# One attention step moved ahead of the weight split, and the meetings around the odd attention replaced by counted waits

### Which function is being tuned?

```python
# even layer: the keys and values of nsa_attention are compressed by a small network
hid = jax.nn.silu(jnp.einsum('bcgf,fh->bcgh', blk, w1))   # 4096 -> 256, for keys and for values
# even layer, at the same time in the kernel: differential attention, 4 heads
a = p[:, :, 0] - lam * p[:, :, 1]
o = jnp.einsum('bhts,bshd->bthd', a, v)
# odd layer: sparse attention, 12 heads on 4 key heads, keys chosen by an index score
y_c = dsa_attention(c_q, c_k, c_v, i_q, i_k, i_w, pos, qk_gain)
y_m = memory_attention(...)
y = jnp.concatenate([y_c * jax.nn.silu(c_z), y_m * jax.nn.silu(m_z)], axis=-1)
x = x + jnp.einsum('bsc,cd->bsd', y, w_out[i])
```

### What was edited?

VectorE runs the side step of a compression slot ahead of the low split of that slot (and within the step the attention ahead of `block`); ScalarE does both hidden activations at the last slot. Around the odd attention the meetings go: TensorE waits for counters, the gating by `silu(c_z)` is folded into the scaling of each unit (kind `silued`), ScalarE loads the exponential's table ahead of the transposes, and its five DMA issues become side steps of the output product that follows.

```diff
-        lambda t, h: Y[:, t, h * DH:(h + 2) * DH], mask=mask2, causal_keys=True))
+        lambda t, h: Y[:, t, h * DH:(h + 2) * DH], mask=mask2, causal_keys=True, kind="silued",
+        gate=lambda t, h: [C_PROJ[:, t, 3664 + (h + i) * DH:3664 + (h + i + 1) * DH] for i in range(2)]))
...
# TensorE
+            if name == "y1b":
+                pe.wait_ge(o_used, plan["ac"].first + 6 + 2 * pair + 2)
...
             for _ in range(ahead):
                 turn_pair(rows)
+            if after:
+                attended(after)
...
-        st.meet()
+        st.take()
         turn(plan["cq"])
         turn(plan["ck"])
-        st.meet()
+        turned(plan["ck"])
+        pe.wait_ge(evac_dve, g_out[1].dve0 + 4)
         attend(plan["ac"])
-        st.meet()
-        out_part(g_out[1], 1, rows="y1b", ahead=2, turning=("x2", (5, 9, 10)))
+        out_part(g_out[1], 1, rows="y1b", ahead=2, turning=("x2", (5, 9, 10)), after=plan["ac"])
...
# ScalarE
             ahead(4 * cmp_first + m, m == 7)
-            if m == 5:
+            if m == 7:
                 hidden(0)
-            if m == 7:
                 hidden(1)
             st.side(side, 4 * cmp_first + m)
...
-        st.meet()
+        act.activation(sm(144), sm(145), ACT.Exp)
         turn(plan["cq"])
         turn(plan["ck"])
-        st.meet()
         attend(plan["ac"])
-        st.meet()
-        load(WPOOL.rearrange("p (g c) e -> p g c e", g=4), ...
-        load(POOLM, ...
...
-        out_part(g_out[1], 1, rows="y1b", fore=2, turning=("x2", (5, 9, 10)))
+        out_part(g_out[1], 1, rows="y1b", fore=2, turning=("x2", (5, 9, 10)), side=pool_loads())
...
# VectorE
+                    elif u["kind"] == "silued":
+                        for i in range(2):
+                            e = dve.scalar_tensor_tensor(out=u["dst"][:, i * P:(i + 1) * P], in0=o[:, i],
+                                                         scalar=sm(RINV + c + i), in1=u["gate"][i],
+                                                         op0=ALU.mult, op1=ALU.mult)
                     else:
                         e = dve.tensor_tensor(hv(u["dst"], 2), o,
...
             for m in range(2, 8):
+                next(steps)
                 block(m)
-                next(steps)
...
             yield from heads
+            st.hand()
...
+        settle()
         for n in range(4 * cmp_first, 4 * cmp_first + 8):
+            st.side(side, n)
             ahead(n, n == 4 * cmp_first + 7)
-            st.side(side, n)
...
-        st.meet()
         turn(plan["cq"])
         turn(plan["ck"])
-        st.meet()
         attend(plan["ac"])
-        gate_by(Y[:, :, 0:1536], C_PROJ[:, :, 3664:5200])
-        st.meet()
         out_part(g_out[1], 1, rows="y1b", fore=2, turning=("x2", (5, 9, 10)))
```

More of the change, by code:

```diff
@@ L847, in gemm, with out_part @@
                       g.order if i == 0 else (0, 1, 2, 3))
-        def out_part(g, p, rows=None, ahead=0, turning=None, side=None):
+        def out_part(g, p, rows=None, ahead=0, turning=None, side=None, after=None):
             first, sum0, steps = g.part(p)
@@ L1770, in dilated_side, with pool_loads @@
             yield from attend_steps(plan["ad"])
+        def pool_loads():
+            load(WPOOL.rearrange("p (g c) e -> p g c e", g=4),
+                 A["w_pool_2"][0].rearrange("g (c p) e -> p g c e", p=P))
+            yield
+            load(POOLM, A["pool"].rearrange("p s g t -> p (s g) t"))
+            yield
+            load(sm(176, 8), A["pool_scale_2"])
+            yield
+            act.dma_start(posi[:], A["positions_2"]).then_inc(late_in, 16)
+            late[0] += 16
+            yield
+            load(inv2[:], A["inv2"])
         def pool_side():
```

### What did one profiled run look like?

How to read it: one execution, slowest core, us unless ns; L and a number is a source line. 1 busy time by engine, 2 the same in 40 slices (tenths; PEclk the granted TensorE clock), 3 DMA queues, 4 the chain that set the end, 5 groups by cost and what they waited for, 6 DMA issues and landing times.

```text
span 2835.2 us, 36703 instructions
## 1 busy us (share of the span) xinstructions
PE 2734.8 (96%) x15058; PEld 2395.9 (85%) x15058; DVE 2116.1 (75%) x2733; ACT 1321.9 (47%) x1495; POOL 240.2 (8%) x141
## 2 busy tenths in 40 slices
PE   7999988999999899999989999999999999999998
PEld 6888868789888788887879999998789978998886
DVE  4655767665668654456556899987989998999898
ACT  4544454454444444334554344554444444444444
POOL 0000000000000000000000000000211111124453
PEclk9999999999999999999999999999999999999999
DMA  6564544345545255544545566678999999999997
GB/s 240 185 209 167 181 168 160 104 157 170 183 162 193 90 186 181 190 164 149 178 137 172 210 221 227 238 254 351 396 380 382 385 417 377 379 361 394 400 398 283
DMA packets 113110, 693.09 MB, mean 244 GB/s; under 512 B 12904, under 2 KB 25952, under 8 KB 34416
## 3 DMA queue, kind: packets, MB, share of 16 engines
q1 hardware_dynamic: 73152, 522.03, 50.3%
q0 software_dynamic: 18832, 136.88, 12.2%
q10 hardware_dynamic: 20960, 31.84, 3.1%
HBM read 676.45 MB, written 13.63 MB: 243 GB/s over the span
## 4 chain that ended last, share of the span: by engine, by line
PE 75%; DVE 14%; ACT 5%; DMA 3%; ACTq 1%; issue 1%; DVEq 0%
PE ps L813 10%; PE ps L815 10%; PE ps L814 10%; PE ps L1279 7%; DVE lo_e L2192 6%; PE ps L1282 4%; PE ps L1319 3%; PE ps L1325 3%; PE ps L1320 3%; PE ps L1321 3%; PE ps L1324 3%; PE ps L871 3%; PE ps L873 3%; PE ps L872 3%; DMA raw_e<-in_w_v 2%; ACT hi_e L1418 2%
## 5 line engine op out<-in xcount | busy, mean ns | idle before, releaser
L2195 DVE TENSOR_TENSOR w_lo<-raw,w_hi 128x2048 fp32r<-128x2048 f32 (+3 forms) x244 | 541.4, 2228 | 314.3 <-ACT w_hi L1421 309.4
L1418 ACT ACTIVATE hi_e<-raw_e 128x2048 fp32r<-128x2048 f32 x256 | 489.5, 1913 | 324.2 <-DMA raw_e<-in_w_v 191.7
L2192 DVE TENSOR_TENSOR lo_e<-raw_e,hi_e 128x2048 fp32r<-128x2048 f32 x256 | 586.3, 2290 | 62.4 <-ACT hi_e L1418 60.0
L1421 ACT ACTIVATE w_hi<-raw 128x2048 fp32r<-128x2048 f32 (+3 forms) x244 | 452.6, 1868 | 334.3 <-DMA raw<-in_w_in_2.0 93.6
L1279 PE MATMUL ps<-hT,hi_e 128*128 128x384 f32 x2048 | 553.2, 351 | 8.6 <-DVE lo_e L2192 6.4
L813 PE MATMUL ps<-w_hi,hT 128*128 128x512 f32 (+3 forms) x1344 | 521.3, 388 | 11.9 <-DVE w_lo L2195 11.4
L815 PE MATMUL ps<-w_hi,hT 128*128 128x512 f32 (+3 forms) x1344 | 514.1, 382 | 0.0
L814 PE MATMUL ps<-w_lo,hT 128*128 128x512 f32 (+3 forms) x1344 | 513.7, 382 | 0.0
L1282 PEld LDWEIGHTS ps<-hT,lo_e 128*128 128x128 f32 x2048 | 370.8, 188 | 0.0
L1282 PE MATMUL ps<-hT,lo_e 128*128 128x192 f32 x2048 | 370.8, 262 | 0.0
L1279 PEld LDWEIGHTS ps<-hT,hi_e 128*128 128x128 f32 x2048 | 310.5, 192 | 12.7 <-DVE lo_e L2192 9.3
(11 more groups left out here) (342 smaller groups left out, 4200.0 us busy)
## 6 DMA issues: line engine op xcount, KB each, us to landing
raw_e<-in_w_u_t SPq DMA_DIRECT2D x128, 1024.0 KB, 6.1
raw_e<-in_w_v SPq DMA_DIRECT2D x128, 1024.0 KB, 9.5
raw<-in_w_in_2.0 SPq DMA_DIRECT2D x32, 1024.0 KB, 4.8
raw<-in_odd_w.0 SPq DMA_DIRECT2D x20, 1024.0 KB, 4.7
raw<-in_even_w.3608 SPq DMA_DIRECT2D x16, 1024.0 KB, 4.9
raw<-in_w_out.0 SPq DMA_DIRECT2D x16, 1024.0 KB, 4.8
raw<-in_w_out.1 SPq DMA_DIRECT2D x16, 1024.0 KB, 4.9
raw<-in_w_out_2.0 SPq DMA_DIRECT2D x16, 1024.0 KB, 4.7
```

The lines of the kernel that those rows point to most:

```text
L1418: act.activation(hi_e[:, e % 3], raw_e[:, e % 5], ACT.Copy).then_inc(hi_done, 1)
L1421: act.activation(w_hi[:, s, 0:size], raw[:, s, 0:size], ACT.Copy).then_inc(hi_done, 1)
L2192: dve.tensor_tensor(lo_e[:, e % 5], raw_e[:, e % 5], hi_e[:, e % 3].bitcast(F32), ALU.subtract).then_inc(lo_done, 1)
L2195: dve.tensor_tensor(w_lo[:, s, 0:size], raw[:, s, 0:size], w_hi[:, s, 0:size].bitcast(F32), ALU.subtract).then_inc(lo_done, 1)
```

### How long did it take before?

| what | value |
|---|---|
| median of 3 runs | 2832.78 us (2830.62 to 2838.1) |
| profiled execution | 2836.99 us, span 2835.2 us |
| granted TensorE clock, mean | 0.992 |
| PE / PEld busy | 2734.8 us (96%) / 2395.9 us (85%) |
| DVE / ACT / POOL busy | 2116.1 us (75%) / 1321.9 us (47%) / 240.2 us (8%) |
| chain that ended last, by engine | PE 75%, DVE 14%, ACT 5%, DMA 3% |
| compression slots | about 374 to 425 us |
| odd attention, transposes to last unit | about 945 to 974 us |

### What did the forecast say?

Both stages were taken to lie on the chain, with TensorE setting the pace after them. Compression 9 us, odd attention about 7 us and perhaps 1 us of clock made 17 us: 2816 us, range 2806 to 2824.

### What happened to the run time?

New time over old: 0.9921, so faster.

| what | before | after |
|---|---|---|
| median | 2833.41 us (4 runs, 2830.62 to 2838.1) | 2812.8 us (4 runs, 2808.65 to 2813.73) |
| ratio after to before | | 0.9921, 95% interval 0.9908 to 0.9934 |
| profiled execution, its span | 2836.99 us, 2835.2 us | 2813.73 us, 2811.9 us |
| compression: first compression product to first even output product | 374.44 to 485.00: 110.56 us | 372.72 to 471.98: 99.26 us |
| odd attention: first transpose to first product behind it | 944.71 to 982.93: 38.22 us | 930.56 to 961.10: 30.54 us |

The kernel is faster by 0.79% of its time by the ratio, with 0.66 to 0.92% as its interval; the medians differ by 20.6 us, 0.73%. The profiled pair differs by more, 23.3 us. The stages, taken from the start times of TensorE's instructions, lost 11.3 us and 7.7 us, and the two steps behind the attention 2.8 us, together 21.8 us.

A forecast was written before the change was run, and what follows sets the result against it.

The forecast's parts named there:

- the ring: Compression slots: low split, maximum, exponentials and high split pace 5.8 us; reordering gives 4.3 to 4.8 us, saving 6 to 7 us.
- the clock: Behind the odd attention's shorter pause: a faster clock gives perhaps 1 us.
- the table loads: Compression slots: doing both hidden activations together removes one table load of 1.28 us and the reload of the exponential's table.
- the drains: Odd attention: getting the drains of the engines' meetings out of the way gives 0.5 us.
- The odd attention: Odd attention stage: table load, gating, meeting drains and DMA issues, 1.3 + 3.4 + 0.5 + 2, give about 7 us.
- the exponential's table: Odd attention, in front of the first exponentials: moving the load under the transposes gives 1.3 us.
- the gating: End of odd attention: folding it into per-unit scaling gives 3.4 us, adding about 0.3 us of VectorE per unit.
- the DMA issues: Odd attention: getting ScalarE's DMA issues out of the way gives 2 us.
- The other side: Both stages: VectorE's head work and heavier scaling become the limit, about 2834 us; chances within 0.3% 0.08, slower 0.02.

### Why was the prediction right, and where its terms were off?

**The main cause.** The forecast was 17 us less, from two stages, 9 us in the compression slots and 7 to 8 us around the odd attention. Measured were 20.6 us by the medians, for the reason given: TensorE stood idle in both stages behind a chain of small work on the other two engines, and the change takes links out of that chain. The two stages weigh about the same. With VectorE's side step moved ahead of the low split in the compression slots, and nothing else, the kernel took 2823.2 us against 2834.48 us. With the part on the odd attention alone it took 2824.09 us. The time came out above the forecast since two terms were larger than forecast, the ring's and the clock's; the table loads merged and the drains gave less than forecast.

**The ring, step held, size too small.** The step said that low split, maximum, exponentials and high split formed a ring of 5.8 us, that the reordering would cut it to 4.3 to 4.8 us per slot, and that five or six slots would give 6 to 7 us. The ring was real: VectorE's idle time of 1.7 to 1.9 us ahead of the early low splits vanished, and the early slots fell from 5.6 to 6.3 us to 3.85 to 4.5 us, about 1.8 us each where the step had 1.2. The term was mis-sized: the reordering alone took 9.8 us out of the stage. The step set the period of a light slot, 5.8 us, against busy times averaged over 25 us of light and heavier slots; four slots in 25 us are 6.25 us each, and against VectorE's 4.34 us of busy time that gives 1.9 us. TensorE's 4.84 us, the other bound, held part of an item at the lower clock. The late slots, hardly counted in the sum, shrank too: the two slots in which VectorE also reduces the query heads took 8.2 and 7.8 us before and 6.65 and 6.75 us after the whole change. The clock is no rival here: with the order of before and a granted clock of 0.97 the stage still took 110.79 us.

**The table loads, step weak.** The step said that merging the two hidden activations saves a load of 1.28 us and a reload, about 2.5 us. With the first activation put back the stage took 1.6 us more, each from one trace. The rest of the saving came back as a wait: TensorE now waits 1.6 us for activations that come only after the last slot. The Trainium skill, "ScalarE: Activation LUTs", section "What ACT_TABLE_LOAD costs", measures about 1283 ns for a load and, with a drain of about 1380 ns, about 2.66 us for a switch of tables. The 1.28 us of every load in these traces agree with the first figure; the drain does not show: with the first activation put back, a load began at 400.02 us right behind the activation before it, and the next activation began at 401.31 us. And a load's length is not its price: that depends on who waits behind it.

**The odd attention, step held, one term empty.** The forecast was 1.3 us for the exponential's table, 3.4 us for the gating, 0.5 us for the drains of the meetings, 2 us for the DMA issues; for the last two it named no row. From the transposes to the end of the units the stage fell from 29.05 to 27.63 us, 1.4 us; the table load on that path had taken 1.28 us, and the meeting ahead of the units went in the same stretch. The 3.94 us pause ahead of the last transposes, gating and meeting, is gone. With the gating alone put back, without a meeting, the pause was 3.91 us: so the gating is all of it, and the drains gave nothing there.

From those transposes to the first product the time fell from 5.23 to 3.07 us, 2.2 us. The trace of before shows the likely cause. ScalarE was issuing DMAs while the transposes ran, and made its first copy of their result only then:

```profile
977.67 0.40 ACTq L1406 DMA_DIRECT2D work<-in_w_pool  x1
...
979.95 0.51 ACTq L1406 DMA_DIRECT2D inv<-in_inv  x1
980.50 2.32 ACT L1508 ACTIVATE hT<-ps 128x256 fp32r<-128x256 f32 x8 [7.96 <-PE ps L897]
```

The first copy came 2.80 us after the first transpose (977.70 to 980.50). With the gating put back but the issues still moved it came 1.15 us after, at a lower clock than that of the whole change, where it came 0.63 us after. The bracket names TensorE as the one that ended the wait, but in neither of those two kernels did the copy need that long behind the transposes. No run has the issues alone put back.

The first meeting gave nothing either: TensorE's pause ahead of the odd query's transposes was 1.42 and 1.43 us in the two kernels that have the meeting and 1.42 to 1.71 us in the four that have it not. TensorE then waits for VectorE's sign instead, which also comes behind VectorE's drain after the last accumulation.

**The other side, which did not come.** The rival was that the heavier scaling and the head work become new limits and give everything back. The scaling takes two operations, 0.61 us together instead of 0.42 us, under units of 1.3 us and more; the units took 27.63 us with either form. The head work does limit the late slots, where TensorE waited 2.2 us for a low split, but it takes back only part: those slots too were shorter than before.

**The clock, as expected and larger.** About 1 us was expected from a faster clock behind the shorter pause. The first two steps of the product behind the odd attention took 5.52 to 5.54 us in the three kernels with the whole odd part. With the odd attention as before they took 8.33 us in the kernel before and 6.87 us in the one with VectorE's order alone, and with the gating put back 6.37 us. So the clock was worth 1.3 to 2.8 us there, by one trace or the other. Busy time of these two steps, before:

```profile
982.90:991.30 8.40, 8.37 (x25) 6.67 (x26) 5.60 (x6) 3.50 (x2) 0.00 (x0) 0.64 0.27 101
```

and after:

```profile
961.10:966.70 5.60, 5.60 (x25) 4.61 (x26) 4.95 (x6) 3.48 (x2) 0.00 (x0) 1.00 0.02 4
```

The same instructions ran at a mean granted clock of 0.64, between the levels 1.2 and 2.4 GHz, and then at 1.00. Before, TensorE had paused 3.94 us and again 2.45 us ahead of the product; after, 1.16 us.

### What carries over to other kernels?

Where no engine is full and yet the stage has a steady period, add up the links that run one behind the other across engines. Here VectorE did its long operation, 2.29 us, ahead of the short one that ScalarE waited for, and that closed such a ring; the swap added no work and took 9.8 us out of the stage. The Trainium skill, "Perfetto Trace Analysis", section "Optimization Strategy", advises finding the gaps on the engine in question and what ends them; here this led through two engines, since TensorE's gaps were ended by ScalarE, and ScalarE's own by VectorE's order. An elementwise pass over a whole result at the end of a stage stood bare on the path, 3.9 us with the wait around it; folded into a per-unit operation that already ran, it was free here: the units took 27.63 us either way.

### What was not expected of the hardware?

TensorE's clock fell at the same place in some executions and not in others. In the compression slots TensorE pauses 1.93 us ahead of the second item in every trace. The item then took 4.41 us in the kernel before (granted clock 0.63) and 4.23 us with the gating put back (0.65), and 2.91 to 2.96 us in the other four (1.00 in the whole change). In the ring of before the slower item cost nothing: from the first compression product to the fourth item it was 15.68 us in the kernel before and 15.68 us in the kernel with the odd part alone, which had no such slow item and waited 2.02 us instead of 0.83 us for ScalarE. Once TensorE sets the slot, it costs its length: in the kernel with the gating put back, the second item's lower clock put the third 1.2 us later than in the whole change (10.79 against 9.57 us after the first). Where VectorE sets the slot it costs nothing again: the seventh item took 4.46 us in the whole change and 2.95 us with the first hidden activation put back, and in both TensorE then waited for a low split. Differences of 1 to 2 us between single traces of these kernels can therefore come from the clock alone.
